# Forget-gate columns in the low-rank tile, doubled keys, a later lambda, and row products that close by token half

## The chip, the cores and the metric

The kernel runs on one core of one Trainium2 chip. The metric is the time of one execution on the device, in microseconds (us). Comparisons are of medians of runs of the two kernels. The engines are called as the profile calls them: PE (TensorE, matrix products), PEld (its weight loads), DVE (VectorE), ACT (ScalarE), POOL (GpSimd) and SP (SyncE, which here only issues DMAs).

## The reference

256 tokens of width 1024, fp32, pass through eight stages. The first block has a retention layer, a PEER layer, differential attention and a second PEER layer, each followed by a layer norm; the second has a swiglu layer, a mixer, a second swiglu layer and a last RMS norm. What the change touches is:

```python
x = layer_norm(DN_ALPHA * x + mix, g, b)            # behind retention, diff attention, both PEER layers
lam = exp(sum(lp[0] * lp[1])) - exp(sum(lp[2] * lp[3])) + lam_init
sc = einsum('bqhmd,bkhmd->bhmqk', qb, kb)           # m = 0, 1: two maps of 64 columns in each head
a = softmax(sc)[:, :, 0] - lam * softmax(sc)[:, :, 1]

p = rms_norm(x, mix_norm) @ w_in                    # rwkv columns, fox columns, gates
p_rwkv = p_shift + (previous token's - p_shift) * mu
q, k, v, f_lo = split(fox columns)                  # f_lo: 8 columns, one forget gate per head
log_f = log_sigmoid(f_lo + f_bias); cum = cumsum(log_f)
s = rms_norm(q) @ rms_norm(k).T * scale + cum[t] - cum[s]     # 8 heads of 64 columns, causal
x = x + 0.5 * swiglu(rms_norm(x)) ; out = rms_norm(x, final_norm)
```

## The kernel before, in words

All weights stream from HBM as 830 tiles of 128 x 1024 fp32 (512 KB). A product is made exact to fp32 by splitting: ACT rounds a tile to its high part `hi` (line 1162, four buffers), DVE (line 1674) or, for some tiles, POOL (line 2535) subtracts it and leaves the low part in the tile's ring buffer (six of them), and PE adds three products: high by high, high by low, low by high. Tile i is loaded when tile i-6 is `eaten`, and its high part is made when tile i-4 is.

Each engine has its own program, written out by hand in the order in which it runs: PE's, ACT's, DVE's (`vector_program`; nearly all of its instructions go through one helper at line 1644), POOL's (`gpsimd_program`) and SP's. An instruction waits on named values of other engines' counters, such as `("eaten", tile)`, `(stage, "T", chunk)` or `(name, "out", q)`. Nothing is reordered at run time.

There are two kinds of product. In the one, the weights tile turns 1024 features into 128 or 256 new ones. In the other, a **row product** (`mat_out_steps`, lines 620 to 622), each tile holds 128 rows of a matrix with 1024 columns, and four sums in four PSUM banks are built over all tiles. Sum q = 2 tt + nh is that of token half tt (128 tokens) and column half nh (512 columns). One tile's part of one sum is a quarter here: three matmuls of 512 columns. Row products end retention (`ret_out`), both PEER layers (`peer_v`), diff attention (`diff_out`), both swiglu layers and the mixer (`w_out`). The last two tiles are taken sum by sum, so that `out` 0 to 3 come one after the other.

Behind a row product stands a norm, and behind that PE transposes the normed rows (line 470, `fp32` through the identity), ACT takes the high parts of the result (line 1174 or 1190), DVE and POOL the low parts, and the first tile of the next stage follows. `layer_norm_start` (DVE) adds the residual and takes `bn_stats` for each sum; POOL takes the power of -1/2 of the variance (line 2542) and, behind it, a shift (line 2555). ACT and DVE apply them, one half each of token half 1. The gain and bias are folded into the next product there, and only made good in `x` later. Ahead of the first swiglu layer `layer_norm` applies gain and bias at once, and the mean square of the RMS norm follows (ACT squares, line 1203; `mean_square` and `scaled` on DVE).

In `diff`, DVE computes lambda from a row of 256 numbers ahead of its first split of the query tiles, and ACT waits for it with an exponential (line 1324). A score of a head is two matmuls of 64 rows (line 768, 771), on partitions 0 to 63 and 64 to 127, the second waiting for the first. In the mixer, the tiles `in_shift` hold the columns of the token shift (tiles 12 and 13 are the low-rank ones, the latter with 32 empty columns); `fox_in` makes q, k and v of the forgetting attention, and the eight forget gates come from 16 fp32 matmuls of a narrow matrix (line 923), a load of their own. Behind them PE transposes q and k (`parts`, line 461), makes the chunk's values (line 934) and products (lines 947, 862), while DVE and ACT make the cumulative log gates. A fox score (lines 981, 982) is a product of 64 rows and one of 8 rows for the gates, for each of two heads, the second head waiting for the first.

## Time and profile before

| what | value |
|---|---|
| median of 3 runs | 2718.01 us (2710.13 to 2719.06) |
| profiled execution | 2714.8 us |
| its span in the profile | 2713.0 us |
| PE, PEld busy | 2644.6 us (97%), 2310.9 us (85%) |
| DVE, ACT, POOL busy | 1916.2 (71%), 1474.5 (54%), 689.1 us (25%) |
| mean granted TensorE clock | 0.987 of full |
| HBM read | 447.75 MB, 166 GB/s over the span |

The page gives shares over the whole span; what a change in one stage is worth is read in the timeline of that stage. A timeline row has the start, the time, the engine, the line, the operation, what it writes and reads, how many of one kind follow each other, and in brackets how long the engine was idle before and what released it.

### The profile page before, as it was taken

How to read it: one execution, taken by the hardware profiler on the slowest of the kernel's cores; microseconds unless marked ns; L12 is line 12 of the kernel's file. 1: busy time of each engine (PE TensorE's matmuls, PEld its weight loads, DVE VectorE, ACT ScalarE, POOL GpSimd, SP SyncE). 2: the span in 40 equal slices, each digit the busy share in tenths (PEclk: the TensorE clock that was granted, in tenths of full speed). 3: DMA queues.
4: the chain of work that ended last, by engine and by line, in shares of the span. 5: the costliest groups of instructions: out<-in, count | busy, mean ns of one | idle time of the engine just before them, and what ended most of it. 6: DMA issues, size and time to landing. Idle time of an engine off the chain costs nothing.

```text
span 2713.0 us, 41495 instructions
## 1 busy us (share of the span) xinstructions
PE 2644.6 (97%) x15904; PEld 2310.9 (85%) x15904; DVE 1916.2 (71%) x3358; ACT 1474.5 (54%) x2395; POOL 689.1 (25%) x340
## 2 busy tenths in 40 slices
PE   9999999999999999889999999999989999999998
PEld 8888889999888886678899998888878887888887
DVE  6656888887666657767898876666677567656774
ACT  4344567777555545545677775555544474433543
POOL 0001887776000001016877770000000020000000
PEclk9999999999999999999999999999999999999999
DMA  6554555545666664345654546666645653113554
GB/s 237 164 176 163 182 185 174 158 158 175 193 194 194 193 190 154 93 148 167 190 179 156 157 156 208 209 193 193 193 150 186 191 173 109 47 55 115 170 186 158
DMA packets 125029, 452.56 MB, mean 167 GB/s; under 512 B 13952, under 2 KB 14080, under 8 KB 124832
## 3 DMA queue, kind: packets, MB, share of 16 engines
q1 hardware_dynamic: 122832, 442.62, 52.2%
q0 software_dynamic: 2000, 7.28, 0.8%
q8 instruction: 128, 2.10, 0.3%
q14 instruction: 69, 0.57, 0.1%
HBM read 447.75 MB, written 2.10 MB: 166 GB/s over the span
## 4 chain that ended last, share of the span: by engine, by line
PE 93%; DVE 5%; issue 1%; ACT 1%; POOL 0%; DMA 0%; SPq 0%; DVEq 0%; POOLq 0%; ACTq 0%
PE ps L589 14%; PE ps L620 11%; PE ps L622 11%; PE ps L621 11%; PE ps L571 7%; PE ps L590 7%; PE ps L573 7%; PE ps L572 7%; PE ps L607 3%; PE ps L609 2%; PE ps L608 2%; DVE W L1644 2%; PE ps L731 2%; PE ps L862 2%; DVE x L1644 1%
## 5 line engine op out<-in xcount | busy, mean ns | idle before, releaser
L1162 ACT ACTIVATE hi<-ring 128x1024 fp32r<-128x1024 f32 x830 | 866.2, 1049 | 200.7 <-PE ps L622 92.5
L2535 POOL TENSOR_TENSOR ring_r<-ring,hi 128x1024 fp32r<-128x1024 f32 x260 | 623.8, 2409 | 1142.7 <-ACT hi L1162 1142.3
L1674 DVE TENSOR_TENSOR ring_r<-ring,hi 128x1024 fp32r<-128x1024 f32 x570 | 694.7, 1224 | 265.1 <-ACT hi L1162 263.7
L589 PE MATMUL ps<-xT_r,hi 128*128 128x512 f32 x1600 | 563.2, 398 | 0.0
L571 PE MATMUL ps<-xT_r,hi 128*128 128x256 f32 x1560 | 452.9, 290 | 0.3 <-DVE ring_r L1674 0.3
L590 PE MATMUL ps<-xT_r,ring_r 128*128 128x256 f32 x1600 | 447.7, 280 | 0.0
L572 PE MATMUL ps<-xT_r,hi 128*128 128x256 f32 x1560 | 440.4, 282 | 0.0
L573 PE MATMUL ps<-xT_r,ring_r 128*128 128x256 f32 x1560 | 440.2, 282 | 0.0
L620 PE MATMUL ps<-hi,oht_r 128*128 128x512 f32 x1040 | 404.9, 389 | 1.4 <-DVE ring_r L1674 1.2
L621 PE MATMUL ps<-ring_r,oht_r 128*128 128x512 f32 x1040 | 404.6, 389 | 0.0
L622 PE MATMUL ps<-hi,oht_r 128*128 128x512 f32 x1040 | 404.6, 389 | 0.0
L589 PEld LDWEIGHTS ps<-xT_r,hi 128*128 128x128 f32 x1600 | 300.5, 188 | 73.2
L590 PEld LDWEIGHTS ps<-xT_r,ring_r 128*128 128x128 f32 x1600 | 301.8, 189 | 0.0
L571 PEld LDWEIGHTS ps<-xT_r,hi 128*128 128x128 f32 x1560 | 298.1, 191 | 2.0 <-issue 1.6
L572 PEld LDWEIGHTS ps<-xT_r,hi 128*128 128x128 f32 x1560 | 298.4, 191 | 0.7 <-issue 0.7
L573 PEld LDWEIGHTS ps<-xT_r,ring_r 128*128 128x128 f32 x1560 | 298.0, 191 | 0.0
L1281 ACT ACTIVATE oht_r<-W 128x256 fp32r<-128x256 f32 x256 | 106.7, 418 | 330.4 <-PE ps L622 330.4
L620 PEld LDWEIGHTS ps<-hi,oht_r 128*128 128x128 f32 x1040 | 195.2, 188 | 42.5 <-DVE ring_r L1674 1.8
L622 PEld LDWEIGHTS ps<-hi,oht_r 128*128 128x128 f32 x1040 | 195.2, 188 | 40.8
L621 PEld LDWEIGHTS ps<-ring_r,oht_r 128*128 128x128 f32 x1040 | 195.2, 188 | 40.4
L1977 DVE TENSOR_TENSOR oht_r<-W,oht_r 128x256 fp32r<-128x256 f32 x256 | 113.8, 445 | 127.7 <-ACT oht_r L1281 127.7
L1270 ACT ACTIVATE oht_h<-oht_h,selT 128x128 f16<-128x128 f16 x256 | 100.9, 394 | 79.7 <-DVE oht_h L1958 79.7
(282 smaller groups left out, 3654.0 us busy)
## 6 DMA issues: line engine op xcount, KB each, us to landing
ring<-in_peer_u SPq DMA_DIRECT2D x256, 512.0 KB, 3.5
ring<-in_peer_v SPq DMA_DIRECT2D x256, 512.0 KB, 4.1
ring<-in_f SPq DMA_DIRECT2D x132, 512.0 KB, 3.6
ring<-in_ret_vg SPq DMA_DIRECT2D x32, 512.0 KB, 3.5
ring<-in_peer_q SPq DMA_DIRECT2D x32, 512.0 KB, 3.5
ring<-in_ret_qk SPq DMA_DIRECT2D x16, 512.0 KB, 3.6
ring<-in_ret_out SPq DMA_DIRECT2D x16, 512.0 KB, 3.5
ring<-in_in_shift SPq DMA_DIRECT2D x14, 512.0 KB, 3.5
```

The source lines that it names most:

```text
L571: pe.matmul(o, h, xT[:, k, 0:256], start=k == 0, stop=False)
L572: pe.matmul(o, h, xT[:, k, 256:512], start=False, stop=False)
L573: ins = pe.matmul(o, l, xT[:, k, 0:256], start=False, stop=k == 7)
L589: pe.matmul(b, h, xT[:, k, :], start=k == 0, stop=k == 7, skip_group_check=True)
L590: ins = pe.matmul(b[:, 0:256], l, xT[:, k, 0:256], start=False, stop=k == 7, skip_group_check=True)
L620: pe.matmul(b, ah, h, start=first, stop=False)
L621: pe.matmul(b, ah, l, start=False, stop=False)
L622: return pe.matmul(b, al, h, start=False, stop=last)
L1162: hid.done(a.activation(hi[m % NH][:, :], ring[j % NR][:, :], ACT.Copy), j)
L1674: lo_v.done(v.tensor_tensor(low_part[j % NR][:, :], ring[j % NR][:, :], as32(hi[m % NH][:, :]), ALU.subtract), j)
L1977: dve.done(v.tensor_tensor(hi_part[:, 256:512], Wv[:, k, :], as32(hi_part[:, 0:256]), ALU.subtract), "prep", l, k)
L2535: lo_p.done(p.tensor_tensor(low_part[j % NR][:, :], ring[j % NR][:, :], as32(hi[m % NH][:, :]), ALU.subtract), j)
```

## The change

It has five parts.

1. The eight forget-gate columns go into empty columns of the second low-rank tile (their mu is 0, so that the token shift leaves them alone). The 16 matmuls, their bank and their load go; DVE adds the bias right behind the first shifted tiles, on partitions 96 to 103.
2. Keys are written twice, once with the second and once with the first 64 rows zero. A diff score is then one matmul of 128 rows and twice the columns, and the fox scores of two heads need no wait between them. POOL writes the zeros. The natural copies of k become two instructions of 64 partitions on DVE and on ACT.
3. DVE computes lambda behind the splits of the first query tiles, and ACT's exponential stands behind the first group of tiles. DVE's `low_parts` takes two splits in between.
4. The last four tiles of every row product are taken by token half: quarters (k0,0) (k1,0) (k2,0) (k0,1) (k1,1) (k3,0) (k2,1) (k3,1) and then those of sums 2 and 3.
5. The norms follow that order: token half 0 is finished ahead of sum 2. Half 1 is normed by DVE alone. Ahead of the first swiglu layer ACT and POOL take the second column half of token half 0. POOL and ACT split the next stage's first tile in between.

On PE, at the end of `ret_out` (ps2 to ps5 are the sums 0 to 3, hi0 to hi3 the last four tiles in order), these rows end 12 rows ahead of the end of the product before:

```order
L620 MATMUL ps2<-hi2,W_r_49 128x512 [waits s_lo_vector]
L621 MATMUL ps2<-ring2_r_52,W_r_49 128x512
L622 MATMUL ps2<-hi2,W_r_49 128x512
L620 MATMUL ps2<-hi3,W_r_49 128x512 [waits s_lo_vector]
L621 MATMUL ps2<-ring3_r_53,W_r_49 128x512
L622 MATMUL ps2<-hi3,W_r_49 128x512
L620 MATMUL ps3<-hi2,W_r_49 128x512
L621 MATMUL ps3<-ring2_r_52,W_r_49 128x512
L622 MATMUL ps3<-hi2,W_r_49 128x512
L620 MATMUL ps3<-hi3,W_r_49 128x512
L621 MATMUL ps3<-ring3_r_53,W_r_49 128x512
L622 MATMUL ps3<-hi3,W_r_49 128x512
```

and these end 24 rows ahead of the end after:

```order
L629 MATMUL ps3<-hi1,W_r_49 128x512
L630 MATMUL ps3<-ring1_r_51,W_r_49 128x512
L631 MATMUL ps3<-hi1,W_r_49 128x512
L629 MATMUL ps2<-hi3,W_r_49 128x512 [waits s_lo_vector]
L630 MATMUL ps2<-ring3_r_53,W_r_49 128x512
L631 MATMUL ps2<-hi3,W_r_49 128x512
L629 MATMUL ps3<-hi2,W_r_49 128x512
L630 MATMUL ps3<-ring2_r_52,W_r_49 128x512
L631 MATMUL ps3<-hi2,W_r_49 128x512
L629 MATMUL ps3<-hi3,W_r_49 128x512
L630 MATMUL ps3<-ring3_r_53,W_r_49 128x512
L631 MATMUL ps3<-hi3,W_r_49 128x512
```

The 48 matmuls are the same; sums 0 and 1 now close in the first half of them, and sums 2 and 3 have the second half to themselves.

On ACT, at the start of `diff` (`ring` tiles are the first query tiles, line 1324 before and 1377 after is lambda's exponential, with the load of its table), before:

```order
L1190 ACTIVATE xT_r_56<-ps3,ncol 128x256 [waits s_matmul]
L1190 ACTIVATE xT_r_56<-ps3,ncol 128x256
L1324 ACT_TABLE_LOAD
L1324 ACTIVATE W<-W 128x2 [waits s_vector]
L1162 ACTIVATE hi2<-ring2 128x1024 [waits s_matmul,s_weight2]
L1162 ACTIVATE hi3<-ring3 128x1024 [waits s_matmul,s_weight3]
L1162 ACTIVATE hi0<-ring4 128x1024 [waits s_matmul,s_weight4]
L1162 ACTIVATE hi1<-ring5 128x1024 [waits s_matmul,s_weight5]
L1332 ACTIVATE W<-ps6 128x512 [waits s_matmul]
L1332 ACTIVATE W<-ps7 128x512 [waits s_matmul]
```

and after:

```order
L1191 ACTIVATE xT_r_56<-ps3,ncol 128x256 [waits s_matmul]
L1191 ACTIVATE xT_r_56<-ps3,ncol 128x256
L1165 ACTIVATE hi2<-ring2 128x1024 [waits s_matmul,s_weight2]
L1165 ACTIVATE hi3<-ring3 128x1024 [waits s_matmul,s_weight3]
L1165 ACTIVATE hi0<-ring4 128x1024 [waits s_matmul,s_weight4]
L1165 ACTIVATE hi1<-ring5 128x1024 [waits s_matmul,s_weight5]
L1339 ACTIVATE W<-ps6 128x512 [waits s_matmul]
L1339 ACTIVATE W<-ps7 128x512 [waits s_matmul]
L1377 ACT_TABLE_LOAD
L1377 ACTIVATE W<-W 128x2 [waits s_vector]
```

The exponential has moved from ahead of four high parts to behind them and the two copies of the first group.

On PE, in the mixer, from the last matmul of `fox_in` to the transposes of q (line 461 before, 470 after), before:

```order
L609 MATMUL ps5<-hi3,xT_r_56 128x512
L923 MATMUL ps7<-xT_r_56,selT 8x256 [waits s_load10,s_scalar]
L923 MATMUL ps7<-xT_r_56,selT 8x256 x15
L461 MATMUL ps6<-con,W 128x128 [waits s_scalar,s_vector]
L461 MATMUL ps6<-con,W 128x128 x3
L461 MATMUL ps4<-con,W 128x128 [waits s_scalar]
```

and after:

```order
L618 MATMUL ps5<-hi3,xT_r_56 128x512
L470 MATMUL ps7<-con,W 128x128 [waits s_scalar,s_vector]
L470 MATMUL ps7<-con,W 128x128 x3
L470 MATMUL ps6<-con,W 128x128 [waits s_scalar]
L470 MATMUL ps6<-con,W 128x128 x3
```

Line 923 and its wait for a load are gone, and the transposes stand right behind `fox_in`.

The core of the diff:

```diff
@@ mat_out_steps
-                last = len(tiles) - (0 if fine else 2)
+                last = len(tiles) - (0 if fine else 4)
...
-                    for q in range(4):
-                        for k in (last, last + 1):
-                            if q == 0:
-                                awaited(k)
-                            ins = quarter(k, q)
-                            if q == 3 and k == last:
-                                mm.done(ins, "eaten", tiles[k])
-                        mm.done(ins, name, "out", q)
+                    k0, k1, k2, k3 = range(last, last + 4)
+                    for k, q in ((k0, 0), (k1, 0), (k2, 0), (k0, 1), (k1, 1), (k3, 0), (k2, 1), (k3, 1)):
+                        if q == 0:
+                            awaited(k)
+                        ins = quarter(k, q)
+                        if k == k3:
+                            mm.done(ins, name, "out", q)
+                    for k in (k0, k1):
+                        quarter(k, 2)
+                        mm.done(quarter(k, 3), "eaten", tiles[k])
+                    quarter(k2, 2)
+                    mm.done(quarter(k3, 2), name, "out", 2)
+                    mm.done(quarter(k2, 3), "eaten", tiles[k2])
+                    mm.done(quarter(k3, 3), name, "out", 3)
@@ diff scores (PE)
-                    ins = pe.matmul(b[:, 0:kw], D_qT[0:64, h, tt * 128:tt * 128 + 128], D_kT[0:64, h, 0:kw], start=True, stop=True)
-                    mm.done(ins, "diff_s0", tt, h)
-                    pe.wait_ge(*at(mm, "diff_s0", tt, h))
-                    ins = pe.matmul(b[:, 256:256 + kw], D_qT[64:128, h, tt * 128:tt * 128 + 128], D_kT[64:128, h, 0:kw],
-                                    start=True, stop=True)
+                    ins = pe.matmul(b.rearrange("p (m k) -> p m k", m=2)[:, :, 0:kw], D_qT[0][:, h, tt * 128:tt * 128 + 128],
+                                    D_k2[:, h, :, 0:kw], start=True, stop=True)
@@ mixer (PE)
-                b = bank("fox_f", among=FX)
-                pe.wait_ge(*loaded("fox"))
-                for k in range(16):
-                    ins = pe.matmul(b[0:8, 0:256], M_wf[:, k // 2 * 8:k // 2 * 8 + 8],
-                                    as32(xT[:, k // 2, k % 2 * 256:k % 2 * 256 + 256]), start=k == 0, stop=k == 15)
-                mm.done(ins, "fox_f")
@@ fox scores (PE)
-                        if m_:
-                            pe.wait_ge(*at(mm, "fox_s0", tt, hp))
-                        pe.matmul(ov, M_fqT[q, hp, tt * 128:tt * 128 + 128], M_fkT[q, hp, 0:kw], start=True, stop=False)
-                        ins = pe.matmul(ov, row.broadcast_to([8, 128]), M_fz[1][:, 0:kw], start=False, stop=True)
-                        mm.done(ins, "fox_s" if m_ else "fox_s0", tt, hp)
+                        pe.matmul(ov, M_fqT[0][:, hp, tt * 128:tt * 128 + 128], M_fkT[m_][:, hp, 0:kw], start=True, stop=False)
+                        ins = pe.matmul(ov, ident[:, 96 + h:97 + h].broadcast_to([128, 128]), M_fzk[:, 0:kw], start=False, stop=True)
+                    mm.done(ins, "fox_s", tt, hp)
@@ natural copies (DVE; the same on ACT)
-                    step(v.tensor_copy, dst[:, c:c + 2, :], j2(ps(stage, "T", c)), name=(stage, "Tn", c))
+                    for to, rows in natural_rows(dst, c):
+                        step(v.tensor_copy, to, j2(ps(stage, "T", c))[rows], name=(stage, "Tn", c))
@@ layer_norm ahead of the first swiglu layer (DVE)
+                added(0)
+                added(1)
+                variance(0)
                 v.wait_ge(*loaded(("gb", l, i)))
...
+                gained(0, slice(0, 512))
+                finished(0)
+                added(2)
+                added(3)
+                variance(1)
+                mean_square(stage, 0)
+                gained(1, slice(0, 1024))
+                finished(2)
+                finished(3)
+                scaled(stage, xs, 0)
+                mean_square(stage, 1)
+                scaled(stage, xs, 1)
@@ peer (POOL)
+                power(rs_r[:, 0:1], "ln", 1, 1, 0)
+                shift(1, 1)
...
+                p.wait_ge(*at(act, "normed", 1, 1))
+                pool.done(p.tensor_tensor(xv, xv, gbt[:, 512:1024], ALU.mult))
+                p.wait_ge(pool.sem, pool.n)
+                pool.done(p.tensor_tensor(xv, xv, gbt[:, 1536:2048], ALU.add), "norm", 1, 1, 1)
+                power(rs_r[:, 1:2], "ln", 1, 1, 1)
+                roots("rms", ("ffn", 1), between=TILE["f1_13", 0])
@@ rms (DVE)
-                for k in range(3):
-                    added(k)
-                mean_square(stage, 0)
-                added(3)
-                scaled(stage, xs, 0)
-                mean_square(stage, 1)
-                scaled(stage, xs, 1)
+                for tt in range(2):
+                    added(tt * 2)
+                    added(tt * 2 + 1)
+                    mean_square(stage, tt)
+                    scaled(stage, xs, tt)
@@ diff (DVE)
-                low_parts(0, 1)
+                low_parts(0, 1, after=((4, TILE["diff_q", 2]), (6, TILE["diff_q", 3])))
...
                 tiles(0, 0, range(4))
+                v.wait_ge(*loaded("diff"))
+                tt_(lp, lv[:, :, 0, :], lv[:, :, 1, :], ALU.mult)
+                red_(D_ls[:, 0:2], lp, ALU.add, name=("lam_in",))
                 tiles(1, 0, range(2))
                 rope(0, 0)
+                v.wait_ge(*at(act, "lam"))
@@ weights (host layout)
+    lo[:, 224:232] = win[:, 3232:3240]
```

## Rows read from the trace of the kernel before

**Rows 1.** The page's chain that ended last, shares of the span by engine.

```profile
PE 93%; DVE 5%; issue 1%; ACT 1%; POOL 0%; DMA 0%; SPq 0%; DVEq 0%; POOLq 0%; ACTq 0%
```

**Rows 2.** PE's waits: line, releaser, us in total, times, longest us.

```profile
PE ps L470 <- DVE W L1644: 14.9, 5, 10.0
```

**Rows 3.** Windows of three turns: us; busy PE, PEld, DVE, ACT, POOL; clock, DMA share, GB/s.

```profile
207.94:214.50 6.56, 2.98 (x19) 1.72 (x17) 4.87 (x9) 3.51 (x6) 1.79 (x4) 0.97 0.44 161
1171.58:1178.05 6.47, 2.77 (x18) 1.72 (x17) 4.78 (x9) 3.49 (x6) 1.71 (x4) 1.00 0.47 162
1978.21:1992.50 14.29, 4.19 (x19) 3.21 (x17) 12.48 (x22) 4.03 (x12) 2.02 (x4) 0.64 0.20 75
```

**Rows 4.** Timelines of PE and DVE behind ret_out: start us, us, what.

```profile
207.26 0.39 PE L622 MATMUL ps<-hi,W_r 128*128 128x512 f32 x1
...
207.94 0.39 PE L622 MATMUL ps<-hi,W_r 128*128 128x512 f32 x1
...
209.35 0.69 DVE L1644 SCALAR_TENSOR_TENSOR x<-x,ps 128x512 f32<-128x512 f32 x1
```

**Rows 5.** Timeline of DVE behind peer_v 1.

```profile
1979.55 0.69 DVE L1644 SCALAR_TENSOR_TENSOR x<-x,ps 128x512 f32<-128x512 f32 x1
...
1981.51 4.26 DVE L1644 SCALAR_TENSOR_TENSOR x<-x,small,xT 128x1024 f32<-128x1024 f32 x4
...
1990.10 1.01 DVE L1644 TENSOR_SCALAR W<-x,small 128x512 f32<-128x512 f32 x2 [0.67 <-POOL small L2542]
```

**Rows 6.** Timelines of DVE and ACT at the program's end.

```profile
2706.35 1.54 DVE L1644 SCALAR_TENSOR_TENSOR x<-x,small,xT 128x512 f32<-128x512 f32 x2
...
2706.78 0.19 ACT L1203 ACTIVATION_READ_ACCUMULATOR W<-x 128x1 f32 x1
```

**Rows 7.** Lines 2535, 1674: duration ns min/median/max; line 2610: us, mean ns.

```profile
L2535 POOL TENSOR_TENSOR ring_r<-ring,hi x260: 2385/2404/2583, 201.4 to 2508.2; 128x1024 fp32r<-128x1024 f32 x130
...
L1674 DVE TENSOR_TENSOR ring_r<-ring,hi x570: 1204/1224/1765, 9.5 to 2695.8; 128x1024 fp32r<-128x1024 f32 x190
...
L2610 POOL MEMSET W<- 128x2048 f32 x5 | 8.8, 1809 | 4.3 <-DVE xT_r L1644 4.3
```

**Rows 8.** Timeline of DVE ahead of ret_out's last tiles.

```profile
198.64 1.23 DVE L1674 TENSOR_TENSOR ring_r<-ring,hi 128x1024 fp32r<-128x1024 f32 x1 [1.50 <-ACT hi L1162]
```

**Rows 9.** Timelines of ACT and PE in the first query tiles of diff.

```profile
1029.09 0.20 ACT L1324 ACTIVATE W<-W 128x2 f32<-128x2 f32 x1 [2.91 <-DVE W L1644]
...
1031.55 0.50 PE L534 MATMUL ps<-hi,xT_r 128*128 128x512 f32 x1 [2.49 <-DVE ring_r L1674]
```

**Rows 10.** Timelines of PE, DVE and ACT behind fox_in.

```profile
2267.32 7.07 PE L923 MATMUL ps<-xT_r,selT 128*8 128x256 f32 x32
2274.33 1.97 PE L461 MATMUL ps<-con,W 128*128 128x128 f32 x16
...
2266.94 1.41 DVE L1644 TENSOR_TENSOR W<-W,small 128x512 f32<-128x512 f32 x2
...
2277.57 0.28 DVE L1644 TENSOR_SCALAR oht<-oht 8x256 f32<-8x256 f32 x1 [1.80 <-ACT oht L1153]
...
2280.83 1.50 DVE L1644 TENSOR_TENSOR W<-ps,selT 128x512 f32<-128x512 f32 x2 [0.33 <-PE ps L947]
...
2267.43 1.09 ACT L1440 ACTIVATE W<-ps 128x512 f32<-128x512 f32 x2 [0.72 <-PE ps L609]
```

**Rows 11.** Timeline of DVE at the copies of k in diff.

```profile
1109.60 1.48 DVE L1644 COPY W<-ps 128x512 f32<-128x512 f32 x2
```

**Rows 12.** Timeline of PE at one fox score.

```profile
2327.13 0.48 PE L982 MATMUL ps<-oht,con 8*128 8x128 f32 x2
2327.67 0.49 PE L981 MATMUL ps<-W 64*128 64x128 f32 x2
2328.09 0.48 PE L982 MATMUL ps<-oht,con 8*128 8x128 f32 x2
```

**Rows 13.** Window of the turn into diff: columns as above.

```profile
1019.80:1026.40 6.60, 6.06 (x18) 4.70 (x19) 5.31 (x10) 5.79 (x10) 3.21 (x5) 0.50 0.01 4
```

More of the change, by code:

```diff
@@ L1313, in peer @@
                     split(TILE["peer_v", l * 128 + k] + 2)
+                if l:
+                    a.wait_ge(*at(pool, "shift", 1, 1))
+                    act.done(a.activation(x[:, 0, 512:1024], x[:, 0, 512:1024], ACT.Identity, scale=rs_r[:, 0:1], bias=rs_m),
+                             "normed", 1, 1)
+                split(TILE["peer_v", l * 128 + 127] + 2)
             def softmax(name, s, p, kw, mx, ss):
@@ L1395, in diff, with ffn @@
                     split(TILE["diff_out", i] + 2)
-            def ffn(n, after):
-                rms(("ffn", n), F_xs, after)
+            def ffn(n):
+                if n == 1:
+                    rms(("ffn", 1), F_xs, lambda k: at(pool if k == 1 else dve, "norm", 1, 1, k))
+                else:
+                    rms(("ffn", 2), F_xs, lambda k: at(dve, "mixer", k), between=TILE["f2_13", 0])
                 split(TILE[f"f{n}_13", 1])
@@ L1630, in scalar_program @@
             peer(1)
-            ffn(1, ("norm", 1, 1))
+            ffn(1)
             mixer()
-            ffn(2, ("mixer",))
-            rms("last", S_xs, ("ffn", 2))
+            ffn(2)
+            rms("last", S_xs, lambda k: at(dve, "ffn", 2, k))
         def vector_program(v):
@@ new lines, in layer_norm, with added, variance @@
+            def layer_norm(src, l, i, stage, xs):
+                gain, bias = gbt[:, 0:1024], gbt[:, 1024:2048]
+                def added(k):
+                    tt, nh = k // 2, k % 2
+                    xv = x[:, tt, nh * 512:nh * 512 + 512]
+                    v.wait_ge(*at(mm, src, "out", k))
+                    stt_(xv, xv, ALPHA, ps(src, k), ALU.mult, ALU.add)
+                    empties(dve, src, k)
+                    step(v.bn_stats, rs_st[:, tt, nh, :], xv)
+                def variance(tt):
```

187 lines of the change are left out of this document (93 added, 94 removed).

## The prediction

> **What bounds the kernel now.** The chain of work that ended last is read first, since the sum is a sum of things on it: TensorE (PE) holds 93% of the span and VectorE (DVE) 5% [rows 1]. So there are two kinds of gain: PE work that goes, and places where PE stands still and DVE's chain is the path. The list of PE's waits says where the second kind is: of its rows the longest is the one at line 470, the transposes that open every block, 14.9 us in five waits, one of them of 10.0 us [rows 2]. Line 470 follows a row product and a norm, and there are seven such turns: ret_out to peer 0, peer_v 0 to diff, diff_out to peer 1, peer_v 1 to ffn 1, ffn 1 to mixer, w_out to ffn 2, and the end. The table of windows gives what PE does in three of them, from the start of the row product's last matmul to the first product behind: 2.98 busy of 6.56 us, 2.77 of 6.47, and 4.19 of 14.29 [rows 3]; a good part of what is busy there is transposes that wait in pieces. Then the timeline of each turn is read: what DVE still had to do when PE fell silent.
>
> **Last four tiles by token half.** One quarter (one tile, one of four outputs) is three matmuls: the same line starts at 207.26 and 207.94, so 0.68 us [rows 4]. Before, the four sums close 10, 12, 14 and 16 quarters after the start of the last four tiles; now 6, 8, 14 and 16. PE's work is the same. DVE needs 1.44 us for the sum and statistics of one output, and outputs close 1.36 us apart, so it was a little late with each, and the variance of token half 0 stood between. The last add begins at 209.35, though its sum was there at 207.94 + 0.39 [rows 4]: 1.02 us late. With both sums of half 0 closed 5.4 us ahead of the end, DVE is free when the last sum closes, and I take 1.02 us in each of the three turns that have this pattern: **3.1 us**. The second piece of token half 1 is now normed on DVE, where ACT did it after a POOL step; that is worth a few tenths either way, and I count nothing.
>
> The turn into ffn 1 has more. There DVE adds at 1979.55, then runs the first four gain-and-bias instructions in 4.26 us, and two more, and scales the second half only at 1990.10 [rows 5]. Afterwards half 0 is done, or given to ACT and POOL, before the product ends. Behind the last add DVE has left: statistics and variance to about 1980.65, the mean square of half 0 0.4, two bias instructions of 512 columns at 1.54 (as two with these operands from 2706.35, [rows 6]), one gain over 1024 columns at (4.26 - 1.54) / 2 = 1.36, scaling of half 0 1.0 (as at 1990.10), and mean square and root of half 1, 1.1: 1986.1 to 1986.3 in place of 1990.10. I take **3.8 us**. What must hold is that POOL's two passes over 512 columns end before the mean square of half 0 is wanted. Half of POOL's 2404 ns for 1024 columns [rows 7] is 1.2 us a pass, from about 1977.1 to 1979.5, with ACT's square behind to 1980.4: just in time. If they are late by their own length, 2.4 us of the 3.8 go.
>
> At the end, DVE finishes half 0 from 2706.35 to 2707.89 while the mean square of half 1 waits behind, though ACT has read out its last square by 2706.97 [rows 6]. With half 0 done before, DVE takes it up at once: **0.9 us**. In the two RMS turns inside, the piece that stood in the way was 1.01 us long in place of 1.54, so 0.4 each, **0.7 us**.
>
> Moved with it: the first two of these tiles are given back after 10 and 12 quarters, where it was 4 and 8, and the second, third and fourth low parts are wanted after 1, 2 and 5 quarters, where it was 4, 8 and 9. In ret_out the last low part starts at 198.64 and takes 1.23 [rows 8], so it is there at 199.87; five quarters after the start of the four tiles (208.33 - 16 x 0.68 = 197.45) is 200.85. The margin is 1.0 us, and I cost it at nothing. The next block's first tile gets its high part 4.08 us ahead of the end and POOL's 2.4 us of low part ends 0.6 us ahead of it; its first product comes some 6 us behind [rows 3].
>
> **Lambda later.** ACT waits for DVE's two lambda sums until 1029.09 for a 0.20 us exponential, and the high parts of the weights queue behind it; PE stands 2.49 us at 1031.55 for the low part of one of them [rows 9]. The change puts the exponential behind the four high parts and sets two low parts among DVE's splits of the norm. The stop goes: **2.5 us**. The table load of the exponential then falls into the key tiles, 0.4 us ahead of being felt; between 0 and 1.3 us of the gain could go there.
>
> **Forget gates.** The 32 records of line 923 run from 2267.32 for 7.07 us, and PE's next work, the transposes of line 461, starts at 2274.33 [rows 10]. That work's input is DVE's scaling of 1.41 us from 2266.94 on, there by 2268.35 and its first part at half of that. The columns now ride in a tile that is multiplied anyway, so PE begins 6.6 us earlier. DVE and ACT must follow: DVE gets the end of ACT's exponential chain at 2277.57 and starts the products at 2280.83 [rows 10]. After, ACT starts behind its two copies (2267.43, 1.09 us) at 2268.5 and ends its chain, 2.6 us with the table load (2274.9 to 2277.5 before), at about 2271.1; DVE then has minimum, difference, scan and one scaling (1.7), the two half copies of k in place of one (1.5, as two copies of this size take [rows 11]), and starts products at 2274.4. **6.3 us**, of which the bounds are 0 and 7.0.
>
> **Keys with zero halves.** In the fox scores the second head's line 981 starts 0.54 us after line 982 of the first (2327.13 to 2327.67), where within the head 0.42 lies between the two lines [rows 12]; the wait between the heads goes at eight places, in a stretch where PE is the bound: **1.0 us**. Contraction over 128 rows in place of 64 has the same columns; I cost it at nothing, and what speaks for it is that the 8-row and the 64-row products of 128 columns show 0.48 to 0.49 us alike [rows 12]. In the diff scores two products become one of twice the width, but the rounds there go at DVE's pace, so that PE's gain of 0.5 us a score is mostly idle time. Against it stand DVE's copies of k: two instructions took 1.48 us [rows 11], and two are added with 64 partitions each, 0.7 us ahead of the first score of each half: net **0.2 us lost**. POOL's memsets fall in stretches where POOL has nothing else on the path.
>
> **The sum.** 3.1 + 3.8 + 0.9 + 0.7 + 2.5 + 6.3 + 1.0 - 0.2 = 18.1 us. The profiled execution took 2714.8 us (span 2713.0 and 1.8 around it), which gives 2696.7. The median of the runs, 2718.01, lies 3.2 higher and would give 2699.9. I set the forecast between: **2698**.
>
> **The rivals.** (a) *The fox stage moves its bound to DVE.* For it: the chain of DVE and ACT from the end of line 923 to the products is 6.4 us long, and DVE gets two more half copies, 1.5. If that chain runs only from the end of DVE's low part at 2269.5, it ends at 2277.4, a gain of 3.4, and a later wait on DVE in the same stage can take more. Against it: part of the chain lies beside PE's transposes. With a gain of 1 to 3.4 in place of 6.3 the time is about 2702. Chance 0.13.
>
> (b) *TensorE's clock holds where it fell.* In the turn into diff the granted clock was 0.50, the lower of its two levels (1.2 of 2.4 GHz), from 1019.8 to 1026.4 [rows 13]: 3.3 of 6.6 us are lost there. In the turn into peer 0 the window shows 0.97 and in that into peer 1 1.00, with the same idle time, and in that into ffn 1 0.64 [rows 3]. So shorter idle time may save a fall in some turns, and a shift of phase may cost one in others. If the turns that fall kept their clock, 3.3 us there and, as an estimate from it for the four others that open behind an idle PE, 1.2 each would be gained on top, some 8 us: 2690. Chance 0.13. The Trainium skill ("TensorE: Matmul & The Clock Gate", Part 1) has the clock follow how busy the engine has lately been, which favours this; the trace agrees that the clock fell behind idle time, but the two turns of equal length with 0.97 and 1.00 show that it is not the idle time alone.
>
> (c) *The tiles are given back too late, and it is slower than before.* In all seven row products the first of the four tiles comes back six quarters, 4.08 us, later. If the next block's first low part or transfer waited for that in full, 7 x 4.08 = 28.6 us would come on top: 2726.6. It decides once the margins of 0.6 us at the low part and some 6 us at the first product are used up [rows 3, 8]. Chance 0.04.
>
> (d) *POOL's new work stops DVE.* A memset of 2048 columns takes 1.8 us [rows 7]. If DVE stood through the two new ones in the turn into diff, 3.6 us go: 2701.6. DVE's split instruction reads two operands as POOL's does, and both run side by side through the peer stages; DVE's 570 show 1204, 1224 and 1765 ns (least, median, most) and POOL's 2385, 2404 and 2583 [rows 7], so none stood for a whole one of the other. Chance 0.05. The Trainium skill ("SBUF — State Buffer", section "SBUF: two separate sides") says that VectorE with two SBUF inputs and GpSimd exclude one another for whole instructions; by that rule the most in DVE's row would be near 3.6 us, the length of one of each, and the trace doesn't show it.
>
> (e) *The change doesn't do what it says with lambda*: the stop of 2.5 us stays, since low parts of the norm on DVE are in the way: 2700.5. Chance 0.05.
>
> **How the numbers follow.** The forecast has 0.60 with its own range of 2691 to 2706, and the rivals 0.40. What a measurement of this kernel can tell from no change is about 0.3%, 8 us: faster is below 2709.9. All cases but (c) lie there, with tails of the forecast and of (a) where the tail's margins don't hold in some turns: faster 0.88, same 0.08, slower 0.04. The range takes in (a), (b), (d) and (e): 2688 to 2709.
>
> **What would show it.** In the profile after: the add of the last output in each turn within 0.5 us of the last row-product matmul's start; second scaling before ffn 1 some 7.5 us behind the row product's last matmul, not 11.5; no PE stop of 2.5 us in the first query tiles; line 923 gone and DVE's products some 7 us behind fox_in's last matmul, not 13.8; no wait between the heads in the fox scores. It is wrong if PE waits at the second, third or fourth of the last four tiles, if the first product of a block waits for a weight tile, or if the granted clock of a turn that kept 1.00 is at 0.50.

## The result, and the profile after

The changed kernel took 2692.41 us (median of 5 runs, 2686.20 to 2693.07), the kernel before 2710.99 us on the same chip (5 runs). The ratio is 0.9912 with a 95% interval of 0.9898 to 0.9927: faster, and by more than the 0.3% that can be told apart. Measured once more, the changed kernel took 2689.88 us against 2717.99, 0.9897 (0.9881 to 0.9912).

| | before | after |
|---|---|---|
| profiled execution, its span | 2714.8, 2713.0 us | 2692.7, 2690.9 us |
| PE, PEld busy | 2644.6, 2310.9 us | 2619.8, 2302.8 us |
| DVE, ACT, POOL busy | 1916.2, 1474.5, 689.1 us | 1929.3, 1473.8, 697.9 us |
| mean granted clock | 0.987 | 0.990 |

The span is 22.1 us shorter, where the forecast's sum was 18.1. The two nearly agree in the total and not in the parts, so the trace is cut into stages. In the timelines, a turn goes from the start of a row product's last matmul to the next stage's first product, and a stage is what lies between two turns (us; "again" is a second profile of the changed kernel):

| | before | after | again |
|---|---|---|---|
| turn into peer 0 / diff / peer 1 | 6.55 / 6.41 / 6.47 | 5.77 / 5.65 / 5.52 | 5.55 / 5.41 / 5.52 |
| turn into ffn 1 | 14.25 | 12.43 | 12.44 |
| turn into mixer / ffn 2 | 5.57 / 5.72 | 5.84 / 6.35 | 6.09 / 6.07 |
| end | 7.90 | 6.90 | 6.90 |
| diff | 149.29 | 146.17 | 149.69 |
| mixer | 332.48 | 317.61 | 312.41 |
| retention, both peers and both ffn | 2178.4 | 2178.7 | 2179.8 |

The turns repeat to 0.3 us. Diff and mixer don't: two profiles of one kernel differ there by 3.5 and 5.2 us, because the clock falls in other places: in diff TensorE was granted 0.95 of its full clock in the one profile and 0.92 in the other, in the mixer 0.98 and 0.99. A difference of a few us between two spans is therefore no measure of an edit here, and every reading below goes by rows of its own place.

The first turns did what was foreseen. PE's waits for its transposes, the rest of before's (beside [rows 2]) and then after's (line 479 is line 470 of before; line, releaser, us, times, longest):

```profile
PE ps L470 <- ACT x L1183: 5.1, 5, 1.9
PE ps L470 <- DVE x L1644: 4.1, 3, 1.5
...
PE ps L479 <- DVE W L1659: 14.6, 3, 8.2
PE ps L479 <- DVE x L1659: 7.1, 4, 2.4
```

They have gone from 24.1 to 21.7 us in all, and the longest from 10.0 to 8.2. In the turn into peer 0, the timelines of DVE and PE show sum 2 added, its statistics, and sum 3:

```profile
208.14 0.69 DVE L1659 BATCH_NORM_STATS2 small<-x 128x6 f32<-128x512 f32 x1
208.94 0.69 DVE L1659 SCALAR_TENSOR_TENSOR x<-x,ps 128x512 f32<-128x512 f32 x1
...
208.35 0.40 PE L631 MATMUL ps<-hi,W_r 128*128 128x512 f32 x1
```

The last add begins 0.59 us behind the last matmul's start, where it was 1.41 ([rows 4]: 207.94 to 209.35). It waits for the statistics in the first of these rows and no longer for a variance of token half 0.

In the turn into ffn 1 the second scaling starts 10.1 us behind the start of the last matmul (1971.48) and 9.7 behind its end; it was 11.9 and 11.5 [rows 3, 5]:

```profile
1981.55 1.01 DVE L1659 TENSOR_SCALAR W<-x,small 128x512 f32<-128x512 f32 x2 [0.66 <-POOL small L2572]
```

In the first query tiles PE now stops for 0.22 us and not 2.49 [rows 9], and the exponential's table is loaded behind the copies:

```profile
1025.26 0.50 PE L543 MATMUL ps<-hi,xT_r 128*128 128x512 f32 x1 [0.22 <-DVE ring_r L1689]
...
1033.50 1.28 ACT L1377 ACT_TABLE_LOAD   x1
```

Behind `fox_in`, PE and DVE:

```profile
2260.41 0.39 PE L618 MATMUL ps<-hi,xT_r 128*128 128x512 f32 x1
2260.65 2.26 PE L470 MATMUL ps<-con,W 128*128 128x128 f32 x16
...
2268.23 3.87 DVE L1659 TENSOR_TENSOR W<-ps,selT 128x512 f32<-128x512 f32 x5
```

The transposes follow the last matmul at once, and DVE's products come 7.82 us behind it (before: 13.8).

At the end, only half 1 is left for DVE to finish:

```profile
2684.45 0.69 DVE L1659 SCALAR_TENSOR_TENSOR x<-ps,x 128x512 f32<-128x512 f32 x1 [0.58 <-PE ps L631]
...
2686.93 1.54 DVE L1659 SCALAR_TENSOR_TENSOR x<-x,small,xT 128x512 f32<-128x512 f32 x2 [0.66 <-POOL small L2572]
```

### The profile page after: what moved, and what is told of

Its sections match the earlier page's. It is cut to its first block, busy times and chain, and to the rows that moved or that the text cites. A ratio compares the mean times of both kernels' runs of the same rounds, so it can differ in the third digit from the quotient of the medians.

```text
span 2690.9 us, 41380 instructions
## 1 busy us (share of the span) xinstructions
PE 2619.8 (97%) x15840; PEld 2302.8 (86%) x15840; DVE 1929.3 (72%) x3362; ACT 1473.8 (55%) x2396; POOL 697.9 (26%) x344
## 4 chain that ended last, share of the span: by engine, by line
PE 92%; DVE 5%; issue 1%; ACT 1%; POOL 0%; DMA 0%; SPq 0%; DVEq 0%; POOLq 0%; ACTq 0%
PE ps L598 14%; PE ps L629 11%; PE ps L630 11%; PE ps L631 11%; PE ps L580 7%; PE ps L599 7%; PE ps L581 7%; PE ps L582 7%; DVE W L1659 3%; PE ps L616 2%; PE ps L618 2%; PE ps L617 2%; PE ps L746 2%; PE ps L875 2%; DVE x L1659 1%
## 5 line engine op out<-in xcount | busy, mean ns | idle before, releaser
L2572 POOL TENSOR_TENSOR small<-small,con 128x1 f32<-128x1 f32 (+2 forms) x22 | 20.5, 934 | 872.3 <-DVE small L1659 872.3
```

## The experiments

All edits are made to the changed kernel. A ratio is to the kernel before, measured along with it on the same chip, with its 95% interval.

### What the fox scores gained

The mixer lost 14.9 us, where 7.3 had been forecast (6.3 for the gates, 1.0 for the wait). A score is two heads; its time is taken from the start of its first matmul to the start of the next product. The three kernels below put back the wait, the 8-row gate product, and all of the old form (64-row keys, 8-row gates, wait).

```diff
@@ e1_wait
+                        if m_:
+                            pe.wait_ge(*at(mm, "fox_s0", tt, hp))
@@ e3_gate8
-   ins = pe.matmul(ov, ident[:, 96 + h:97 + h].broadcast_to([128, 128]), M_fzk[:, 0:kw], start=False, stop=True)
+   ins = pe.matmul(ov, ident[F_ROWS, 96 + h:97 + h].broadcast_to([8, 128]), M_fzk[F_ROWS, 0:kw], start=False, stop=True)
@@ e2_rows8: both of these, and
+   q = slice(m_ * 64, m_ * 64 + 64)
+   pe.matmul(ov, M_fqT[0][q, hp, tt * 128:tt * 128 + 128], M_fkT[m_][q, hp, 0:kw], start=True, stop=False)
```

> The changed kernel with the wait between the two heads of a fox score put back; the products keep their 128 rows. Theory A (a product of 64 or 8 rows costs some 0.2 us more than one of 128 rows, whatever its width, and that is where the mixer's extra gain came from): the second head starts about 0.1 us later at eight places, span 2691 to 2693. Theory B (the wait between the heads was what cost): the scores go back to 1.78 us at 128 columns, 0.88 us more at each of eight places, span near 2698.

> The changed kernel with only the gates' product of a fox score on 8 rows; keys on 128 rows, no wait. Theory A: the 16 gate products take 0.42 in place of 0.22 us at 128 columns and 0.63 in place of 0.43 at 256, 3.2 us, span near 2694, more if the clock falls. Theory B: no change, 2691.

> The changed kernel with the fox scores as before: keys on 64 rows, gates on 8 rows, the wait between the heads. Theory A and B both: eight scores 0.88 us longer each, 7 us, span near 2698; with the granted clock falling again in the score stage another 3 to 5 us, up to 2703. Theory C (the mixer's extra gain was the phase of the clock alone and has nothing to do with the scores): within 2 us of 2691.

| | score of 128 / 256 keys, us | median us | ratio |
|---|---|---|---|
| before | 1.78 / 2.62 | | 1 |
| e2_rows8 | 1.79 / 2.63 | 2700.27 | 0.9944 (0.9928 to 0.9961) |
| e3_gate8 | 1.56 / 2.41 | 2694.78 | 0.9936 (0.9915 to 0.9957) |
| e1_wait | 1.21 / 2.05 | 2695.52 | 0.9930 (0.9913 to 0.9946) |
| after | 0.90 / 1.73 | 2692.41 | 0.9912 (0.9898 to 0.9927) |

These hold for seven of the eight scores; the second one waits for DVE in every kernel and takes 2.3 to 2.4 us. The sums over the eight are 18.2 (before and e2), 16.6 (e3), 14.2 (e1) and 11.9 us (after). So the wait alone costs 2.3 us, the 8-row gates alone 4.7, and all of the old form 6.3: none of the expectations is the whole of it, and the parts don't add up. With the wait in place the rows are worth 4.0 us; the prediction had costed them at nothing. With the old rows the wait is worth less than in e1: the 0.12 us a score that [rows 12] show, 1.0 us in eight. e2 has before's score times to 0.01 us, so nothing else is in it. By medians only e2 stands apart from the 0.9898 to 0.9927 of the changed kernel; from its second measurement, 0.9881 to 0.9912, e1 and e3 stand apart by a hair.

Why the rows matter is seen on PEld, the weight loads, beside PE (a product of fp32 shows as two records, x2). Before, in the score of [rows 12] (start, us, engine):

```profile
2326.40 0.39 PE L862 MATMUL ps<-W 128*128 128x128 f32 x2
2326.71 0.29 PEld L981 LDWEIGHTS ps<-W 64*128 64x128 f32 x2
...
2327.13 0.29 PEld L982 LDWEIGHTS ps<-oht,con 8*128 8x128 f32 x2
```

The loads of lines 981 and 982 start together with their own matmuls (2326.72 and 2327.13), so nothing runs beside them. After, with 128 rows:

```profile
2309.71 0.39 PE L984 MATMUL ps<-W 128*128 128x128 f32 x2
2309.83 0.30 PEld L985 LDWEIGHTS ps<-oht,con 128*128 128x128 f32 x2
2309.93 0.39 PE L985 MATMUL ps<-oht,con 128*128 128x128 f32 x2
2310.05 0.30 PEld L984 LDWEIGHTS ps<-spare,W 128*128 128x128 f32 x2
```

Each load starts 0.10 to 0.11 us ahead of its matmul, under the one that runs, and a pair comes every 0.22 us, not every 0.42. (That nothing is reordered at run time holds for the matmuls: a load can start while the matmul ahead of it runs.) And in e3_gate8, where only the gates have 8 rows:

```profile
2311.68 0.39 PE L984 MATMUL ps<-W 128*128 128x128 f32 x2
2311.99 0.29 PEld L985 LDWEIGHTS ps<-oht,con 8*128 8x128 f32 x2
2311.99 0.48 PE L985 MATMUL ps<-oht,con 8*128 8x128 f32 x2
2312.41 0.30 PEld L984 LDWEIGHTS ps<-spare,W 128*128 128x128 f32 x2
```

The 8-row load is late, and so is the 128-row load behind it. The 0.2 us is the same for 256 keys, so it does not go by width.

Up to here the cause could be few rows, or a change of rows from one product to the next. Line 912 of before tells them apart. It is four products of 8 rows and 256 columns behind one another, with products of 128 rows on both sides:

```profile
2224.29 1.99 PE L912 MATMUL ps<-oht 8*128 8x256 f32 x8
2224.29 1.59 PEld L912 LDWEIGHTS ps<-oht 8*128 8x128 f32 x8
```

The next product starts at 2226.21, so a product takes 0.48 us. In the scores of 256 keys a product takes 2.63 / 4 = 0.66 us with the old rows and the wait, and 1.73 / 4 = 0.43 with 128 rows. In line 912 only the steps behind the first record and behind the last are longer (0.32 and 0.30 us); between them a record follows every 0.22 us, with its load ahead. So few rows cost next to nothing by themselves. The load is late where a product uses other rows than the one before it. The old score has five such changes (128 to 64, 8, 64, 8 and 128 rows), that of e3 four, the new one none; as an estimate from the score times, a change costs (1.56 - 0.90) / 4 = 0.17 us in e3 and (1.79 - 0.90) / 5 = 0.18 in e2, its wait included. Whether the number of the rows counts or their place, and what in the engine holds the load back, no run here shows.

### The gates' columns

Sixteen narrow matmuls put back behind `fox_in`, with any eight columns (their result isn't used), and DVE's bias add behind them:

```diff
@@ e4_narrow
+                b = bank("fox_f", among=FX)
+                for k in range(16):
+                    ins = pe.matmul(b[0:8, 0:256], ident[:, 96:104],
+                                    as32(xT[:, k // 2, k % 2 * 256:k % 2 * 256 + 256]), start=k == 0, stop=k == 15)
```

> The changed kernel with sixteen narrow fp32 matmuls put back behind fox_in (their result is not used; the gates still come from the low-rank tile), and with DVE's bias add behind them as before. Theory A (the merge into the low-rank tile is worth what the prediction said, 6.3 us): the stage from the mixer's first product to the end of w_out is 6 to 7 us longer than in the changed kernel, span near 2697. Rival (a) of the prediction (DVE and ACT bound the stage, so that PE's 7 us are mostly idle time): 1 to 3.4 us longer, span 2692 to 2694.

It took 2700.50 us, 0.9941 (0.9925 to 0.9957). Its timelines of PE and DVE:

```profile
2265.39 0.39 PE L618 MATMUL ps<-hi,xT_r 128*128 128x512 f32 x1
2265.71 7.07 PE L935 MATMUL ps<-xT_r,con 128*8 128x256 f32 x32
...
2279.39 3.08 DVE L1664 TENSOR_TENSOR W<-ps,selT 128x512 f32<-128x512 f32 x4
```

The products stand 14.0 us behind `fox_in` again, 6.2 more than after. At its place the forecast's 6.3 us is confirmed, and rival (a), in which DVE becomes the bound there, falls. The whole mixer, 321.6 us here, is 4.0 us longer than in the first profile of the changed kernel and 9.2 longer than in the second, and is no measure.

### POOL's split against DVE in the turns

The turns into mixer and ffn 2 grew by 0.3 and 0.6 us instead of shrinking. In the first, after (DVE, then POOL):

```profile
2165.58 3.03 DVE L1659 TENSOR_SCALAR W<-x,small 128x512 f32<-128x512 f32 x2 [0.66 <-POOL small L2572]
2168.71 1.49 DVE L1659 SCALAR_TENSOR_TENSOR x<-ps,x 128x512 f32<-128x512 f32 x2
...
2165.64 2.67 POOL L2565 TENSOR_TENSOR ring_r<-ring,hi 128x1024 fp32r<-128x1024 f32 x1
```

The pair of scalings takes 3.03 us, where it took 1.01 [rows 5], for as long as POOL's split of the next first tile runs, and the last two adds come late behind it. In the turn into ffn 1:

```profile
1974.42 4.90 DVE L1659 SCALAR_TENSOR_TENSOR x<-x,small,xT 128x1024 f32<-128x1024 f32 x3
...
1974.00 2.11 POOL L2572 TENSOR_TENSOR small<-small,con 128x1 f32<-128x1 f32 x2 [0.86 <-DVE small L1659]
1976.09 2.68 POOL L2565 TENSOR_TENSOR ring_r<-ring,hi 128x1024 fp32r<-128x1024 f32 x1
```

Two kernels move that split: POOL waits for DVE's scaling of half 0, and ahead of ffn 1 DVE does the split itself, in e5 where it stood ahead of the first add, in e6 in DVE's wait for the second root.

```diff
@@ e5_apart, e6_apart2
                 if between is not None:
+                    p.wait_ge(*at(dve, *name, 0, 1))
                     split(between)
...
-        add("f1_13", i, "V" if i else "P")
+        add("f1_13", i, "V")
...
                 scaled(stage, xs, 0)
                 mean_square(stage, 1)
+                split(TILE["f1_13", 0])
@@ e6_apart2 alone
-                    split(TILE["peer_v", l * 128 + k] + 2)
+                    split(min(TILE["peer_v", l * 128 + k] + 2, TILE["peer_v", l * 128 + 127]))
```

> The changed kernel with POOL's low part of the next stage's first tile held back until DVE has scaled token half 0, in the turns ffn 1 to mixer and w_out to ffn 2, and with DVE instead of POOL making that low part ahead of ffn 1. Theory L (POOL's subtraction of 2.4 us stops DVE's scaling and gain instructions for its length, which took from the tail what the new order gave): DVE's pair of scalings goes from 3.03 back to 1.0 us, its three gain and bias instructions ahead of ffn 1 from 4.90 to 2.9; the last adds come 0.9 us earlier in two turns, ffn 1 starts 1.4 us earlier; in all 3 us, span near 2688. Rival (DVE is slow there for another reason, POOL is not to blame): the durations stay at 3.03 and 4.90, span 2691 or, for the extra work on DVE, 2692.

> As e5_apart, with DVE's low part of ffn 1's first tile in its wait for the second root, not ahead of the first add. Theory L: the turn into ffn 1 takes 11.0 us from the last row-product matmul's start to the first product (12.43 in the changed kernel), those into mixer and ffn 2 stay at 4.9 and 5.0 (5.84 and 6.35), in all 3.7 us less than the changed kernel, span near 2687 with the clock's own swings of 2 to 3 us. Rival (POOL is not what stops DVE ahead of ffn 1): 12.4 to 13 us there.

e5 took 2690.02 us, 0.9910 (0.9893 to 0.9926), e6 2691.57, 0.9911 (0.9896 to 0.9925). DVE and POOL in e6, at the two places:

```profile
1973.82 3.01 DVE L1659 SCALAR_TENSOR_TENSOR x<-x,small,xT 128x1024 f32<-128x1024 f32 x3
...
2163.44 1.01 DVE L1659 TENSOR_SCALAR W<-x,small 128x512 f32<-128x512 f32 x2 [0.65 <-POOL small L2573]
...
2164.53 2.39 POOL L2566 TENSOR_TENSOR ring_r<-ring,hi 128x1024 fp32r<-128x1024 f32 x1 [1.13 <-DVE W L1659]
```

With the split out of the way the scalings take 1.01 us again and the three gain-and-bias instructions 3.01, not 4.90, and POOL's split itself 2.39, not 2.67. Not all of DVE's work is stopped: beside POOL's split in the turn into peer 0 (2.41 us from 206.37) the add and the statistics of sum 2 take 0.69 us each, as elsewhere. The turns into ffn 1, mixer and ffn 2 fall from 12.43, 5.84 and 6.35 to 11.45, 4.88 and 5.04 us, 3.3 in all. (In e5 the turn into ffn 1 is 15.85 long, because the split of 1.22 us and its wait for ACT's high part, 5.33 us of idle DVE, stand ahead of the first add.) This is a mechanism shown by its own rows; in the whole time it is less than can be told apart (see e6_again below).

### The order of the last tiles

The tail is put back to two tiles taken sum by sum, with the new norms kept:

```diff
@@ e7_two_tiles
-                last = len(tiles) - (0 if fine else 4)
+                last = len(tiles) - (0 if fine else 2)
...
+                    for q in range(4):
+                        for k in (last, last + 1):
```

> The changed kernel with the last two tiles of a row product taken sum by sum as before; the norms stay as changed. Theory A (the early sums of token half 0 are what shortens the turns): the three layer-norm turns 6.3 to 6.6 us in place of 5.5 to 5.8, the one into ffn 1 14 to 15 in place of 12.43, the end 7.5 to 7.9 in place of 6.88; in all 6 us more, span near 2697. Rival (the norms' own new order does it, and the tail only moves waits): 1 us or less, span 2691 to 2692.

It took 2703.43 us, 0.9951 (0.9936 to 0.9966). Its turns are 6.33, 6.40 and 6.27 us (after: 5.5 to 5.8), 14.99 into ffn 1, 8.92 and 9.14 into mixer and ffn 2, and 9.13 at the end: 13 us more than after, where 6 had been expected. PE's waits show the longest stop back:

```profile
PE ps L479 <- DVE W L1653: 21.2, 5, 10.8
```

The early sums carry the gain in the turns. Without them the new norms make the last three turns and the end longer than before's. In the turn into mixer, for one, the scalings of half 0 stand beside POOL's split (the first takes 2.61 us), and the adds of sums 2 and 3 come behind them, the first 3.4 us behind the start of the last matmul.

### Lambda

```diff
@@ e8_lambda (ACT; DVE's sums and low_parts are put back likewise)
                 normed(0, 1)
+                a.wait_ge(*at(dve, "lam_in"))
+                act.done(a.activation(D_ls[:, 2:4], D_ls[:, 0:2], ACT.Exp), "lam")
```

> The changed kernel with lambda's sums and exponential at the start of diff again and no splits inside the low parts of the norm. Theory A: PE stands 2.3 to 2.5 us in the first query tiles again, span near 2693. Rival (e) of the prediction (the stop is another's): no change, 2691.

It took 2698.87 us, 0.9934 (0.9918 to 0.9949). Its timelines of ACT and PE:

```profile
1028.64 0.20 ACT L1333 ACTIVATE W<-W 128x2 f32<-128x2 f32 x1 [2.87 <-DVE W L1658]
...
1031.10 0.80 PE L543 MATMUL ps<-hi,xT_r 128*128 128x512 f32 x1 [4.42 <-DVE ring_r L1688]
1031.70 0.63 PE L544 MATMUL ps<-ring_r,xT_r 128*128 128x512 f32 x1
```

ACT's wait is as long as in [rows 9], but PE now stands for 4.42 us and not 2.49. The windows from diff's first product to that stop, of before and then of e8, and the one behind the stop in e8 (busy PE, PEld, DVE, ACT, POOL; then clock, DMA share, GB/s):

```profile
1022.29:1029.06 6.77, 6.77 (x21) 5.10 (x20) 6.09 (x12) 3.87 (x7) 5.09 (x7) 0.69 0.00 0
...
1021.88:1026.68 4.80, 4.80 (x20) 3.65 (x20) 4.30 (x9) 3.87 (x7) 3.39 (x5) 1.00 0.00 0
1031.10:1036.00 4.90, 4.90 (x12) 3.84 (x13) 2.22 (x2) 0.58 (x1) 1.91 (x3) 0.50 0.49 135
```

PE comes to the stop 10.2 us behind the start of the row product's last matmul (1016.48 here, 1015.88 before) and not 13.2. Of these 3.0 us the shorter turn is 1.0, and the clock, granted 1.00 and not 0.69, 2.0. The stop ends 14.6 us behind that matmul and not 15.7. So the turn's gain stays; what is waited away is the clock's. Behind the longer stop PE goes on at the lower of its two levels (0.63 us a matmul, 0.39 elsewhere). The diff of e8 is 155.3 us long, against 145.9 to 149.8 in every other kernel here. With the stop at 4.42 us, lambda's move counts for more than the 2.49 it was priced at; it was not run alone.

### Once more, and the doubled keys of diff

The changed kernel, e6, the old form of the diff scores (two products of 64 rows with the wait, one copy of k, no memset), and both edits together were measured side by side:

```diff
@@ e9_diff, e10_both
-    ins = pe.matmul(b.rearrange("p (m k) -> p m k", m=2)[:, :, 0:kw], D_qT[0][:, h, tt * 128:tt * 128 + 128],
-                    D_k2[:, h, :, 0:kw], start=True, stop=True)
+    ins = pe.matmul(b[:, 0:kw], D_qT[0][0:64, h, tt * 128:tt * 128 + 128], D_kT[0][0:64, h, 0:kw], start=True, stop=True)
+    mm.done(ins, "diff_s0", tt, h)
+    pe.wait_ge(*at(mm, "diff_s0", tt, h))
```

> The changed kernel as it is, beside the others of this call: 0.9912 of the kernel before, as in the first comparison, within 0.0015.

> The kernel of e6_apart2 (POOL's low parts kept away from DVE's norm work), beside the changed kernel. Theory L, by the turns of the first profile (11.45, 4.88 and 5.0 us in place of 12.43, 5.84 and 6.35): 3.3 us less than after_again, ratio to it 0.9988. Rival (the clock's swings take it back): within 1 us of after_again.

> The changed kernel with diff's scores as two products of 64 rows with a wait and k in one copy, as before; no zeros written by POOL there. Prediction's term (two more copies on DVE, 0.7 us ahead of each half, against shorter scores): the stage from diff's first product to the end of diff_out 0.2 to 0.7 us shorter than in after_again. Theory A (a product of 64 rows costs 0.2 us more): the scores lie beside DVE's softmax and PE waits for DVE there, so no more than 0.5 us is given back.

> e6_apart2 and e9_diff together. If both terms are as expected: 3.5 to 4 us less than after_again, ratio to it 0.9986.

| | median us | ratio | turns into ffn 1 / mixer / ffn 2 | diff / mixer |
|---|---|---|---|---|
| after_again | 2689.88 | 0.9897 (0.9881 to 0.9912) | 12.44 / 6.09 / 6.07 | 149.69 / 312.41 |
| e6_again | 2689.97 | 0.9898 (0.9882 to 0.9914) | 11.45 / 4.88 / 5.09 | 146.73 / 314.67 |
| e9_diff | 2689.44 | 0.9896 (0.9880 to 0.9911) | 12.43 / 6.10 / 6.42 | 148.41 / 312.33 |
| e10_both | 2688.19 | 0.9890 (0.9873 to 0.9908) | 11.45 / 4.88 / 5.04 | 145.93 / 316.34 |

e6's shorter turns repeat to 0.05 us, and the medians don't show them: the intervals are 0.3% wide, 8 us, so 3.3 us can be neither seen nor excluded. That the doubled keys of diff move the whole time isn't shown either way. No version is measurably better than the changed kernel.

At their place they do cost something. From diff's first product to its first score the time repeats well: 43.3 us before, 40.7 to 40.8 in the two profiles of the changed kernel and in e1 to e6, 41.0 in e7, 40.2 in e9 and e10, and 46.5 in e8. So the doubled keys lose 0.6 us ahead of the first scores. PE's last wait there, before and after:

```profile
1062.65 0.47 PE L607 MATMUL ps<-hi,xT_r 128*128 128x512 f32 x1 [0.95 <-ACT W L1196]
...
1057.58 0.47 PE L616 MATMUL ps<-hi,xT_r 128*128 128x512 f32 x1 [1.71 <-ACT W L1198]
```

It waits for ACT's copies, of which there are now two in place of one; in e9 it is 0.95 us again. Behind the first scores nothing is told apart.

## Why the prediction was right or wrong

The sign, the range and most steps held. That the sum came within 4.0 us of the 22.1 is luck in part: the fox scores gave 5.3 us more than forecast, the turns together 4.1 less.

| step | forecast us | rows show |
|---|---|---|
| three turns behind layer norms | 3.1 | 2.5 (again: 3.0) |
| turn into ffn 1 | 3.8 | 1.8 |
| end | 0.9 | 1.0 |
| two RMS turns | 0.7 | -0.9 |
| lambda | 2.5 | 2.3 |
| gates' columns | 6.3 | 6.0 |
| fox scores | 1.0 | 6.3 |
| diff scores and copies | -0.2 | -0.6 ahead of the first scores; behind them not told apart |

The rows come to 18.4 of the 22.1 us. The remaining 3.7 lie in the mixer (14.9 - 6.0 - 6.3 = 2.6) and in diff (3.1 - 2.3 + 0.6 = 1.4), less 0.3 in the other stages. These two lengths move with the clock: diff got 3.1 us shorter in this profile and 0.4 longer in the next, with the same stop of 2.3 us gone. An estimate from the traces, a stage's length times the share of the clock that was not granted, gives 9.2 us lost in the mixer before, 6.8 after and 2.5 in the second profile, and 10.6, 7.5 and 11.4 in diff. These differences have the size of what no row holds and of the swing between the two profiles. The prediction put such swings inside a stage at nothing; that an edit moved the clock is not shown.

**Fox scores, mis-sized.** The step that failed is "Contraction over 128 rows in place of 64 has the same columns; I cost it at nothing". The wait's 1.0 us was read rightly for the old rows; the other 5.3 of the 6.3 us lie in the changes of rows between the products. What the nothing was read from, 0.48 us for 64 and for 8 rows alike [rows 12], compares two products that both stand behind a change. The row that would have told stands 0.3 us ahead of that score in the trace of before (line 862, shown above): a pair of 128-row products of 128 columns with 0.39 us, and the score's loads starting with their matmuls.

**The turns with POOL's split, wrong.** The step that failed is rival (d)'s dismissal: that DVE's and POOL's splits "run side by side through the peer stages", with durations that leave no room for one stopping the other. They hardly run at the same time. Windows of before, of line 1674's instructions (DVE) and then of line 2535's (POOL):

```profile
100.00:200.00 100.00, 40.44 (x34) 1.00 0.55 171
300.00:400.00 100.00, 0.00 (x0) 1.00 0.59 186
...
100.00:200.00 100.00, 0.00 (x0) 1.00 0.55 171
300.00:400.00 100.00, 84.73 (x36) 1.00 0.59 186
```

Where POOL splits, DVE doesn't. The minima and medians of [rows 7] are those of two engines that take turns by stage, and say nothing of both at once. The Trainium skill ("SBUF — State Buffer", section "SBUF: two separate sides") states the exclusion for whole instructions; the runs agree with it (3.03 against 1.01 us, 4.90 against 3.01), and the prediction was wrong to set it aside. It was also looked for at the wrong place: the prediction priced the memsets, not the new split in the norms, which the diff shows. DVE's two splits that lie wholly beside the memsets in the turn into diff took 1.21 and 1.23 us, as elsewhere: the memsets stopped nothing. The price of the new split is the 1.9 us in the turn into ffn 1 (4.90 - 3.01, of the 2.0 that are missing) and the sign of the RMS turns. In e6, with the split moved, the two RMS turns are 0.7 us shorter than before's each, and the one into ffn 1 gets back 1.0: there DVE makes the split, and POOL's root beside it takes 1.39 us in place of some 0.55.

**The step from the sum to the forecast.** The profiled execution was put to the median by adding 1.3 us, since the median shown was 3.2 above it. The kernel before, measured four times, had medians of 2711.0, 2713.2, 2717.6 and 2718.0, so the first median was as good as chance. Of the 5.6 us between 2698 and 2692.41 this is 1.3; 4.0 are the steps above, the 3.7 us that no row holds among them, and 0.3 is the distance of the changed kernel's profiled execution from its median.

**Right:** the gates' columns, where e4 gives the forecast's size and excludes rival (a); lambda, the stop being gone (rival (e) falls); the end; and the turns behind the layer norms, with the last add 0.59 us behind the last matmul, 0.1 later than was said would show it. Rival (c) falls: PE waits for none of the last four tiles, and no first product of a block waits for a weight tile. Of the other signs, the second scaling ahead of ffn 1 missed: 9.7 us behind the last matmul's end, where some 7.5 had been said. The turn into peer 1 kept its clock of 1.00. **In part:** rival (b). The stretch that lies as far behind `peer_v` 0's last matmul as the one with 0.50 in [rows 13] (window of after: busy PE, PEld, DVE, ACT, POOL; then clock, DMA share, GB/s) has 0.77, and 0.74 in the second profile:

```profile
1017.92:1024.52 6.60, 6.60 (x27) 5.40 (x27) 6.00 (x10) 5.65 (x10) 3.46 (x5) 0.77 0.08 32
```

No gain can be counted on from it: the clock falls in other places instead, as in the turn into peer 0, granted 0.97 before, 0.81 after and 1.00 in the second profile.

## What to carry to other kernels

Short fp32 products that follow one another should use the same rows before a wait between them is thought about. Filling 64 and 8 rows up to 128 with zeros was worth 4.0 of the 6.3 us that the scores gained with the wait in place, and 5.3 counted behind the wait's own 1.0. Before a contention is dismissed from durations, ask for both instructions in the same window; two medians of a whole run say nothing if the engines alternate by stage. An early sum pays only if the work that is put into the freed time doesn't stop the engine that was freed.

## What was not expected of the hardware

**Loads at a change of rows.** An fp32 product that uses other rows than the one before it (64 behind 128, 8 behind 64, 128 behind 8) cost some 0.2 us more than one that uses the same (0.42 against 0.22 a pair at 128 columns): its weights are loaded only when the matmul before is done. In a run of 8-row products the loads come ahead as they do in a run of 128-row ones (line 912).

**The clock's place.** With equal instructions the granted clock falls in different places from one execution to the next. Windows of one stretch of the program in after, then in the second profile of the same kernel:

```profile
2404.00:2424.00 20.00, 19.23 (x111) 17.19 (x111) 9.43 (x20) 4.79 (x9) 1.01 (x1) 0.83 0.26 79
...
2408.40:2428.40 20.00, 19.23 (x140) 17.57 (x139) 10.28 (x22) 5.03 (x10) 1.01 (x1) 1.00 0.25 80
```

From the same instruction on (line 1069) the program is the same, PE is busy for 19.23 us of each, and it is granted 0.83 in one and 1.00 in the other (111 and 140 of its instructions fit in). Nine profiles with the new scores and gates have a mixer between 312.3 and 317.8 us. What sets the place stays open, and with it whether the 3.7 us that no row holds belong to the change.

**POOL's own share.** The stop works both ways: POOL's two small powers took 2.11 us beside DVE's gain-and-bias instructions in the turn into ffn 1 (the second 1.60), some 0.55 each elsewhere.
